# Gathering the tokens of expert groups 1 to 3 together, in two parts

## What was changed

Group 0 is gathered as before, but its stationary operand is now read from xs with a stride of 8 elements, and the copies to xf are gone. ScalarE and VectorE split xs into x_hi and x_lo (fp32r) during group 0. Before halves 9 and 12 of group 0, TensorE gathers the tokens of groups 1 to 3 at once, with 384 moving columns, once with x_hi and once with x_lo into the same PSUM sum. ScalarE scales the result and writes it to x_staged. At each group's end xg_hi and xg_lo are formed from x_staged, without TensorE. The selection matrix is now three tiles, of which sel_r (groups 1 to 3) is fp32r. The transposed hidden block of the last expert of a group is formed inside the "down" before it, in every group.

```diff
@@ -185,7 +184,9 @@
-        sel = sb("sel", [P, T, SLOTS])
+        sel_first = sb("sel_first", [P, T, P])
+        sel_r = sb("sel_r", [P, T, (NG - 1) * P], F32R)
+        sel_late = sb("sel_late", [P, T, P])
         selT = sb("selT", [P, NG + 1, SEQ], F32R)
         silu = sb("silu", [P, 2, DE])
...
@@ -196,7 +197,7 @@
         sb("experts_to_a_kilobyte", [P, PAD_E])
         hidT_hi = sb("hidT_hi", [P, 2, 2, P], F32R)
         hidT_lo = sb("hidT_lo", [P, 2, 2, P], F32R)
-        xf = sb("xf", [P, T, KD, P])
+        x_lo = sb("x_lo", [P, T, D], F32R)
         y_hi = sb("y_hi", [P, D], F32R)
         y_lo = sb("y_lo", [P, D], F32R)
         squared = ExitStack()
...
@@ -406,6 +419,22 @@
         def gathered(g, h, k):
             return ps[:, h if g else h + 2 * (k // 2), P * k:P * k + P]
+
+        def sel(t, g):
+
+            if g == 0:
+                return sel_first[:, t, :]
+            if g == NG:
+                return sel_late[:, t, :]
+            return sel_r[:, t, P * (g - 1):P * g].bitcast(F32)
+
+        def operand_steps(g, h):
+
+            if g == 0:
+                return 4 * (h + 1)
+            if g < NG:
+                return KD + 2 * (g - 1) + h + 1
+            return KD + 2 * (NG - 1) + 4 * (h + 1)
         def joined(banks):
...
@@ -677,31 +706,37 @@
                 total = stat[:, 4, 0, t:t + 1] if c else ssq_half[:, 0, t:t + 1]
                 act.activation(sq[:, t, v], xs[:, t, v], ACT.Square, accum_out=total).then_inc(ssq_ready, 1)
-            def x1_permuted(c, t):
-                half = xs[:, t, BANK * c:BANK * c + BANK].rearrange("p (j k) -> p j k", k=KD)
-                act.activation(xf[:, t, :, P // 2 * c:P // 2 * (c + 1)].rearrange("p k j -> p j k"), half, ACT.Copy)\
-                    .then_inc(xf_ready, 1)
-
             for t in range(T):
                 x1_square(0, t)
-            for t in range(T):
-                x1_permuted(0, t)
             x1_square(1, 0)
             split_hi(N_MIX + 2)
             x1_square(1, 1)
-            for t in range(T):
-                x1_permuted(1, t)
             split_hi(N_MIX + 3)
             act.wait_ge(gmax_ready, 1)
             act.activation(gt[:, 1, :, :], gt[:, 0, :, :], ACT.Exp).then_inc(gexp_ready, 1)
             def gathered_hi(g, h):
-                act.wait_ge(tokens_gathered, 2 * g + h + 1)
+                act.wait_ge(tokens_gathered, 2 * min(g, 1) + h + 1)
                 for k in range(4):
                     b = 4 * h + k
                     act.activation(xg_hi[:, b, :], gathered(g, h, k), ACT.Copy, scale=g_ffn[:, b:b + 1])\
                         .then_inc(xghi_ready, 1)
+
+            def staged(h):
+
+                act.wait_ge(rest_gathered, h + 1)
+                for k in range(4):
+                    b = 4 * h + k
+                    act.activation(x_staged[h][:, k, :, :].rearrange("p g s -> p (g s)"), ps[:, 4 + k, 0:(NG - 1) * P],
+                                   ACT.Copy, scale=g_ffn[:, b:b + 1]).then_inc(staged_ready, 1)
+
+            def staged_hi(g, h):
+
+                if h == 0:
+                    act.wait_ge(half_used, N_MIX + PER_GROUP * (g - 1) + order.index(("up1", EPG - 1)) + 1)
+                act.wait_ge(staged_ready, 4 * (h + 1))
+                act.activation(xg_hi[:, 4 * h:4 * h + 4, :], x_staged[h][:, :, g - 1, :], ACT.Copy).then_inc(xghi_ready, 1)
             def turned_hi(e, g):
                 act.wait_ge(hid_turned, EPG * g + e + 1)
@@ -728,11 +763,17 @@
                         turned_hi(e - 1, g)
                     if what == "down" and e < EPG - 1:
                         gate(e + 1, g)
-                    if what == "down" and e == EPG - 2 and not more:
+                    if what == "down" and e == EPG - 2:
                         turned_hi(e + 1, g)
                     if what == "down" and e == EPG - 1 and more:
-                        turned_hi(e, g)
-                        gathered_hi(g + 1, 0)
+                        staged_hi(g + 1, 0)
+                    if g == 0 and j == 3:
+                        act.activation(x_hi[:].rearrange("p t d -> p (t d)"), xs[:].rearrange("p t d -> p (t d)"),
+                                       ACT.Copy).then_inc(x_hi_ready, 1)
+                    if g == 0 and j == 10:
+                        staged(0)
+                    if g == 0 and j == 13:
+                        staged(1)
                     if (more or j + AHEAD_E < PER_GROUP) and not (g == 0 and j == 0):
                         split_hi(first + j + AHEAD_E)
                     if g == 0 and j == 6:
@@ -740,7 +781,7 @@
                         act.activation(selT[:, 0:NG, :].rearrange("p a b -> p (a b)"), joined(ps[:, 4:6, :]), ACT.Copy)\
                             .then_inc(selT_ready, 1)
                 if more:
-                    gathered_hi(g + 1, 1)
+                    staged_hi(g + 1, 1)
                 if again:
                     act.wait_ge(output_done, 2 * T)
                 elif g:
...
@@ -1054,10 +1095,16 @@
                 for k in range(4):
                     b = 4 * h + k
                     if k % 2 == 0:
-                        dve.wait_ge(xghi_ready, KD * g + 4 * h + (4 if g else k + 2))
+                        dve.wait_ge(xghi_ready, operand_steps(g, h) - (0 if g or k else 2))
                     dve.scalar_tensor_tensor(xg_lo[:, b, :], gathered(g, h, k), g_ffn[:, b:b + 1],
                                              xg_hi[:, b, :], ALU.mult, ALU.subtract).then_inc(xglo_ready, 1)
+
+            def staged_lo(g, h):
+
+                dve.wait_ge(xghi_ready, operand_steps(g, h))
+                dve.tensor_tensor(xg_lo[:, 4 * h:4 * h + 4, :], x_staged[h][:, :, g - 1, :], xg_hi[:, 4 * h:4 * h + 4, :],
+                                  ALU.subtract).then_inc(xglo_ready, 1)
             def over(ap, n):
...
@@ -1168,11 +1215,16 @@
                     if what == "down" and e == EPG - 2:
                         turned_lo(e + 1, g)
                     if what == "down" and e == EPG - 1 and more:
-                        gathered_lo(g + 1, 0)
+                        staged_lo(g + 1, 0)
+                    if g == 0 and j in (5, 7):
+                        t = (j - 5) // 2
+                        dve.wait_ge(x_hi_ready, 1)
+                        dve.tensor_tensor(x_lo[:, t, :], xs[:, t, :], x_hi[:, t, :], ALU.subtract)\
+                           .then_inc(x_lo_ready, 1)
                     if more or j + AHEAD_E < PER_GROUP:
                         split_lo(first + j + AHEAD_E)
                 if more:
-                    gathered_lo(g + 1, 1)
+                    staged_lo(g + 1, 1)
                 for c in range(2):
                     v = slice(BANK * c, BANK * c + BANK)
...
@@ -1495,11 +1547,27 @@
                 for k in range(4):
                     for t in range(T):
-                        ins = pe.matmul(gathered(g, h, k), xf[:, t, 4 * h + k, :], sel[:, t, P * g:P * g + P],
+                        ins = pe.matmul(gathered(g, h, k), xs[:, t, 4 * h + k:D:KD], sel(t, g),
                                         start=t == 0, stop=t == T - 1)
                 ins.then_inc(tokens_gathered, 1)
-            pe.wait_ge(xf_ready, 2 * T)
+            def gather_rest(h):
+
+                if h == 0:
+                    pe.wait_ge(selT_ready, 1)
+                    pe.wait_ge(comb_ready, 1)
+                    pe.wait_ge(x_lo_ready, T)
+                else:
+                    pe.wait_ge(staged_ready, 4)
+                for k in range(4):
+                    for t in range(T):
+                        for part in (x_hi, x_lo):
+                            ins = pe.matmul(ps[:, 4 + k, 0:(NG - 1) * P], part[:, t, 4 * h + k:D:KD],
+                                            sel_r[:, t, :], start=t == 0 and part is x_hi,
+                                            stop=t == T - 1 and part is x_lo)
+                ins.then_inc(rest_gathered, 1)
+
+            pe.wait_ge(x1_ready, 2 * T)
             pe.wait_ge(sel0_ready, T)
             gather(0, 0)
             gather(0, 1)
...
@@ -1536,8 +1604,7 @@
             def scatter(g):
                 if g == 0:
-                    pe.wait_ge(selT_ready, 1)
-                    pe.wait_ge(comb_ready, 1)
+                    pe.wait_ge(staged_ready, KD)
                     pe.wait_ge(ctl_ready, 1)
                 for c in range(2):
                     pe.wait_ge(ylo_ready, 2 * g + c + 1)
...
@@ -1589,11 +1656,11 @@
                                         hi[:, k, v], lo[:, k, v], e == 0 and k == 0, e == EPG - 1 and k == 1)
                         if e == EPG - 1 and c == 0:
                             ins.then_inc(sum_done, 1)
-                        if e == EPG - 2 and c == 0 and not more:
+                        if e == EPG - 2 and c == 0:
                             turn_hidden(EPG - 1, g)
                 ins.then_inc(half_used, 1)
-            def group(g, more):
+            def group(g):
```

(45 more changed lines are left out.)

## The program it belongs to

```python
h = rmsnorm(x, norm_ffn[l])
x = x + hier_moe(h, w_group_router[l], b_group_router[l], w_expert_router[l],
                 b_expert_router[l], w_gate_up[l], w_down[l])
...
g_p, g_idx = lax.top_k(g_prob, 1)
...
out = jnp.zeros_like(t)
for e in range(N_EXPERTS):
    gu = t @ w_gate_up[e]
    y = (jax.nn.silu(gu[:, :D_EXPERT]) * gu[:, D_EXPERT:]) @ w_down[e]
    out = out + combine[:, e:e + 1] * y
```

## Baseline

| | |
|---|---|
| median time of 3 runs | 559.22 us |
| time of the profiled execution | 560.72 us |
| its span in the profile | 559.0 us |
| TensorE matmul (PE) busy | 536.9 us, 96% |
| TensorE weight load (PEld) busy | 457.9 us, 82% |
| VectorE (DVE) busy | 420.7 us, 75% |
| ScalarE (ACT) busy | 348.7 us, 62% |
| HBM over the span | 255 GB/s |
| granted TensorE clock, mean | 0.994 |

### Its profile

How to read it: one execution, slowest core, us unless ns; L and a number is a source line. 1 busy time by engine, 2 the same in 40 slices (tenths; PEclk the granted TensorE clock), 3 DMA queues, 4 the chain that set the end, 5 groups by cost and what they waited for, 6 DMA issues and landing times.

```text
span 559.0 us, 6839 instructions
## 1 busy us (share of the span) xinstructions
PE 536.9 (96%) x2743; PEld 457.9 (82%) x2743; DVE 420.7 (75%) x453; ACT 348.7 (62%) x370; POOL 29.4 (5%) x64
## 2 busy tenths in 40 slices
PE   2999999999999999999999999999999999999993
PEld 2999898888888888887888888888888888888881
DVE  3784467866556656678888978898889888888965
ACT  6553654864542535385687767777677777777743
POOL 5332000000000000012000000000000000000000
PEclk9999999999999999999999999999999999999997
DMA  8976564444444656473999987999979999799302
GB/s 295 378 243 202 199 224 150 151 151 150 151 150 151 222 158 221 153 303 134 348 336 381 361 312 294 383 365 372 340 287 351 370 382 358 251 361 375 142 0 78
DMA packets 35123, 143.02 MB, mean 256 GB/s; under 512 B 2872, under 2 KB 4976, under 8 KB 22672
## 3 DMA queue, kind: packets, MB, share of 16 engines
q1 hardware_dynamic: 34128, 141.30, 70.0%
q0 software_dynamic: 672, 1.24, 0.8%
q10 hardware_dynamic: 288, 0.00, 0.0%
HBM read 141.49 MB, written 1.05 MB: 255 GB/s over the span
## 4 chain that ended last, share of the span: by engine, by line
issue 53%; PE 42%; DMA 1%; ACT 1%; DVE 1%; POOL 1%; SPq 0%; POOLq 0%; DVEq 0%
PE ps L1221 37%; DMA raw<-in_w_in 1%; PE ps L1281 1%; PE ps L1303 1%; POOL sel L537 1%; PE ps L1392 1%; PE ps L1333 1%; ACT w_hi L554 1%; PE ps L1293 0%; PE ps L1326 0%; PE ps L1455 0%; PE ps L1311 0%; PE ps L1317 0%; DVE hT_lo L838 0%; PE ps L1368 0%
## 5 line engine op out<-in xcount | busy, mean ns | idle before, releaser
L797 DVE TENSOR_TENSOR w_lo<-raw,w_hi 128x2048 fp32r<-128x2048 f32 (+2 forms) x99 | 221.8, 2242 | 71.8 <-ACT w_hi L554 69.8
L554 ACT ACTIVATE w_hi<-raw 128x2048 fp32r<-128x2048 f32 (+2 forms) x99 | 185.4, 1877 | 90.5 <-PE ps L1221 89.5
L1221 PE MATMUL ps<-w_hi,xg_hi 128*128 128x512 f32 x192 | 77.0, 401 | 1.0 <-DVE xg_lo L1058 1.0
L1221 PE MATMUL ps<-w_hi,hT_hi 128*128 128x512 f32 (+2 forms) x192 | 74.8, 389 | 0.5 <-DVE hT_lo L838 0.5
L1221 PE MATMUL ps<-w_hi,xg_lo 128*128 128x512 f32 x192 | 75.2, 391 | 0.0
L1221 PE MATMUL ps<-w_lo,xg_hi 128*128 128x512 f32 x192 | 74.8, 390 | 0.0
L1221 PE MATMUL ps<-w_hi,hT_lo 128*128 128x512 f32 (+2 forms) x192 | 73.4, 382 | 0.0
L1221 PE MATMUL ps<-w_lo,hT_hi 128*128 128x512 f32 (+2 forms) x192 | 73.3, 382 | 0.0
L1221 PEld LDWEIGHTS ps<-w_hi,xg_hi 128*128 128x128 f32 x192 | 36.3, 189 | 8.2 <-issue 1.2
L1221 PEld LDWEIGHTS ps<-w_hi,xg_lo 128*128 128x128 f32 x192 | 36.0, 188 | 7.9
L1221 PEld LDWEIGHTS ps<-w_hi,hT_hi 128*128 128x128 f32 x192 | 36.9, 192 | 6.7 <-DVE hT_lo L838 0.9
(11 more groups left out here) (272 smaller groups left out, 905.7 us busy)
## 6 DMA issues: line engine op xcount, KB each, us to landing
raw<-in_w_gate_up SPq DMA_DIRECT2D x52, 1024.0 KB, 5.2
raw<-in_w_in SPq DMA_DIRECT2D x22, 1024.0 KB, 5.3
raw<-in_w_down SPq DMA_DIRECT2D x20, 1024.0 KB, 5.6
raw_more<-in_w_gate_up SPq DMA_DIRECT2D x12, 1024.0 KB, 4.9
raw_more<-in_w_down SPq DMA_DIRECT2D x12, 1024.0 KB, 5.9
raw<-in_w_o SPq DMA_DIRECT2D x4, 1024.0 KB, 5.0
raw<-in_w_c_out SPq DMA_DIRECT2D x2, 1024.0 KB, 4.9
raw<-in_w_b_out SPq DMA_DIRECT2D x2, 1024.0 KB, 4.7
```

Source lines behind the costliest of these rows:

```text
L554: act.activation(dst, src, ACT.Copy).then_inc(hi_ready, 1)
L797: dve.tensor_tensor(dst, src, hi, ALU.subtract).then_inc(lo_ready, 1)
L1221: ins = pe.matmul(dst, a, b, start=first and i == 0, stop=last and i == 2, skip_group_check=True)
```

## A guess before measuring

The prediction took TensorE to bound the kernel throughout the mixture: 10.3 us of gathers removed less 5.7 us added gives 4.6 us less, with 0.3 us of stall likeliest. It forecast 554.9 us, range 553.6 to 557.3 us.

## Timing with the edit

Slower: a run takes 1.7% more time than it did.

The changed kernel takes 569.53 us (median of 4 runs, 568.74 to 570.6) where the kernel before takes 559.02 us (4 runs, 558.77 to 560.92): the ratio is 1.0169, with a 95% interval of 1.014 to 1.0198. It is 10.5 us slower. The prediction was 554.9 us.

The account below looks back on a forecast made before the run.

Parts of the forecast that it names:

- TensorE bounds the mixture, so its own work is what counts: Whole mixture: TensorE busy for all 65.0 us of a group 1 stretch, so only TensorE's own time counts.
- Six half gathers of 1.71 us go: Groups 1 to 3: six half gathers of 1.71 us removed from TensorE's path, 10.3 us less.
- The permuting copies were not waited for: The copies to xf that go: nothing waited for them, so removing them was given no gain.
- The stride of the stationary operand costs nothing: Joint gather for groups 1 to 3: 32 matmuls of 384 columns add 5.6 to 5.8 us, with no stride cost.
- The moved transposition and the order at a group's end: Group ends: one subtraction replaces four smaller ones, freeing VectorE a little; no size given, and no cost for the moved transposition.
- Up to 1 us of stall in group 0, likeliest 0.3: Group 0: new splits and staging copies on ScalarE and VectorE stall TensorE up to 1 us, likeliest 0.3.
- The transfers stay hidden: Mixture: 24 halves need 67 us of DMA against about 70 us of TensorE per group, so transfers stay narrowly hidden.
- The way to the other side: Group 0: new work of 1.9 + 2.2 + 4 us reaches TensorE in full, 562.7 us; slower by over 0.5%: chance 0.06.
- The forecast gain of 4.6 us: TensorE's gathers: 10.3 us removed less 5.7 us added for the joint gather, 4.6 us less.

## Afterwards

### Why the prediction was wrong

The changed kernel took 569.5 us beside 559.0 us, against a forecast of 554.9. Some 0.7 of these 10.5 us lie in the first 26 us of the execution, where the times of every kernel fall on two levels; from VectorE's first operation on the router's logits to the end the difference is 9.8 us. It comes mainly from two costs, both on TensorE's path, of about 5 and 7 us, which outweigh the 4.6 us that the gathers themselves gave. One is the stride of the gathers' stationary operand: with contiguous operands put back in the changed kernel, it took 564.5 instead of 569.5 us. The other is the group ends, where TensorE now loses 2.4 us three times. With ScalarE alone reordered so that it no longer stands in a wait ahead of its split, the changed kernel took 565.8 us, and 4.4 us less from the logits on. With both mended it took 560.3 us beside 558.9 us for the kernel before, a ratio of 1.0014.

- **TensorE bounds the mixture, so its own work is what counts.** Right in its first half: TensorE is busy 95% of the span. Wrong in its second: 9.1 us of what the change added are not work of TensorE but its waits for VectorE, 7.2 at the group ends and 1.9 in group 0.
- **Six half gathers of 1.71 us go.** Right: none is left. A later group's period fell from 72.9 to 70.5 us once ScalarE's order was mended, 2.4 of the 3.4 us of its gathers, the rest being a wait for the last hidden block.
- **The permuting copies were not waited for.** Right: from the first matmul of 288 columns, in the mixers, to the start of group 0's gather it is 227.4 us with the copies and without.
- **The stride of the stationary operand costs nothing.** Wrong, and the first step that failed. The forecast had 5.6 to 5.8 us for the joint gather of groups 1 to 3 and nothing for group 0. A weight load took 336 to 338 ns with the stride of 8 float32 and 188 to 192 ns without, and the pace of matmuls went from 0.17 to 0.24 us at 384 columns. The joint gather took 8.0 us, and 5.7 us with contiguous operands, just the forecast's figure. The gather of group 0 and the split behind it took 2.8 us more. With the stride as the only edit to the kernel before, one run took 574.9 us, where the kernel before takes 560.5 us on that chip.
  The Trainium skill, "Advanced Engine Details and Errata", section "SBUF Cachelines", says that SBUF is read in lines of 16 bytes, and that at least two accesses have to fall on a line for full speed. By that rule, the trace agrees: at 32 bytes every element has its own line, and the load took 338 ns. The transposed hidden blocks, read at 8 bytes, two to a line, loaded in 196 ns.
- **The moved transposition and the order at a group's end.** This is the second step that failed. The forecast said only that VectorE's smaller subtraction frees it a little there (it did: 0.68 us instead of 1.13), and took the chain of ScalarE and VectorE at a group's end for free, since TensorE had not waited there. But the gathers that were to go covered that chain: a half gather of 1.71 us stood before the last "down" and another behind it. With them gone the chain was the longer. The transposition of the last hidden block also moved ahead, into the "down" before: TensorE then waited 0.9 us for that block, and ScalarE stood 2.3 us in a wait for the transposed block with a split behind it, so that the operands of the next group came 1.2 us late. ScalarE's order alone gave back 4.4 us by the profiles (3.7 us by medians that mix the two levels). The transposition put back where it was, with ScalarE's order, gave 3.7 us: the wait for the block went, but one of 1.02 us a group for its transposed low part took its place, as no gather stood there any more. Cutting one of VectorE's splits in two around the product that forms the last hidden block gave 1.7 us more by the profiles, on top of both mendings (2.5 us by medians).
  The Trainium skill, "TensorE: Matmul & The Clock Gate", section "Architectural detail: the array is 16× 32×32, not 1× 128×128", calls the queues of ScalarE and VectorE strictly first in, first out. By that rule, the trace agrees: ScalarE began its split 0.28 us after the start of the operation that had waited, although TensorE had freed the split's target by 333.61 us, 3.0 us earlier, when the silu that waits for the same half began. With the split put ahead of that operation, it began 0.37 us after the start of that silu.
- **Up to 1 us of stall in group 0, likeliest 0.3.** Mis-sized. The new work was of the size forecast (x_hi 1.9 us, x_lo 2.4 us, the staging copies 4.0 us), but two waits for the low part of a transposed block lose 1.9 us. The first falls behind the subtraction that makes x_lo, the second behind the staging copies; that these cause them is read from the timeline and was not tested.
- **The transfers stay hidden.** Right: 364 GB/s in a stretch of group 1, with no wait of TensorE or ScalarE on them of note.
- **The way to the other side.** It was named as new work of 8.1 us of ScalarE and VectorE reaching TensorE in full, for 562.7 us. The work itself reached it by at most 1.9 us; their order and the lost cover reached it by 7.2 us.

The forecast gain of 4.6 us was a fair sum for the gathers alone: it is 10.3 - 5.7. In the kernel with both costs mended it was spent on waits of about 1 us at three group ends and 1.9 us in group 0. The best kernel, in which VectorE's split is cut in two as well, took 557.8 us beside 558.9 us, and is 1.2 us shorter from the logits on; by its terms (-4.6, +1.9, +0.3 three times) it should be 1.8, and the last 0.6 us are not placed.

### What to carry to other kernels

Before work is taken off the busiest engine, look at what the other engines do meanwhile: an engine without idle time may be covering a chain, and here a gain of 4.6 us turned to waits of 5 us even with contiguous operands and ScalarE's order mended. When an operation moves forward on one engine, follow the queue of each engine that waits for it, since all that stands behind that wait moves too. And price a stationary operand's layout by the weight loads of the same stride in the trace; four copies on an engine off the path were cheaper than a stride on the path.

### What the runs showed that I had not expected

- A weight load of 128x128 float32 or fp32r took 188 to 192 ns contiguous, 196 ns at a stride of 2 elements and 335 to 338 ns at a stride of 8, the same for both types. The record of a load in step with matmuls overlaps them; what counts is that the pace of matmuls behind a load of 338 ns was 0.24 us at 384 columns and at 128 alike.
- The two levels of each kernel's times, some 1.8 us apart (the kernel before: 558.7 to 559.0 and 560.4 to 561.0 us). In the profiles of the changed kernel and of the one with the transposition put back, the 384-column matmuls start 0.17 us apart from the second on, and the first of 288 columns starts at 23.5 to 23.6 us. In the six others it starts at 25.0 to 25.7 us; in the kernel before 15 of them, from the second on, are 0.32 us apart. That is the time of 384 columns at 1.2 GHz, yet the granted clock reads 1.00 in that stretch. What makes the slower start in some executions is open. This is the kernel before:

```profile
15.18 0.52 PE L1221 MATMUL ps<-w_lo,hT_hi 128*128 128x384 f32 x1
15.50 0.52 PE L1221 MATMUL ps<-w_hi,hT_lo 128*128 128x384 f32 x1
```

- A wait recorded as 1.20 us cost 1.36 us from start to start: the record of a matmul is 0.39 us long where the pace is 0.23, so the first 0.16 us of the idle time lie under it. The second matmul after a wait starts 0.31 us after the first instead of 0.23 us; the same 0.31 us stands behind the 128-column matmuls of a gather or a transposition, with no wait at all.
